# Latent attentions: scores in 64-row and 32-row products, groups of four heads, three pairs of lag, eight probability buffers

## The chip, the core and the metric

The kernel runs on one core of a Trainium2 chip. The metric is the device time of one execution in microseconds (us), as the median of several executions. One further execution was taken with the hardware profiler; all rows below come from it.

## What is computed

The kernel computes two transformer blocks in a row (512 positions, width 1024, float32). The change touches one part of each: an attention with low-rank ("latent") queries and keys, 8 heads. Each head's query and key have 96 features: 64 that are not rotated and 32 that are rotated by position. The rotated 32 features of the key are the same for all heads. In the first block (`dsa`) the mask comes from a selection of the 128 best keys of each query, made by the first block's index scores; in the second (`mla`) it is plainly causal. Cut to what matters:

```python
q_nope, q_rope = q[..., :64], rope(q[..., 64:], pos)          # 8 heads each
k = concat([k_nope, broadcast_to(k_rope, (B, S, 8, 32))], -1)  # one k_rope for all heads
s = einsum('bqhd,bkhd->bhqk', q, k) * 96 ** -0.5               # d = 64 + 32
s = where(mask, s, -inf)
p = softmax(s, axis=-1)
out = einsum('bhqk,bkhd->bqhd', p, v)                          # v: 64 features a head
```

## The kernel before, in words

The kernel is written for the five engines by hand: each stage is a block in which every engine runs its own list of instructions in order, and semaphores order them among each other. A stage ends when all engines have come to its end, and the next begins then. Nothing of a later stage's arithmetic runs in an earlier one; some DMAs do.

Around each latent attention the stages are, in order:

1. `stage_turn` "lat": the latents (positions on the partitions) are turned by TensorE so that features lie on the partitions.
2. `stage_project` "uq1" / "uq2": four products give the queries (two halves of 384 columns, 4 heads of 96 each) and the keys and values. ScalarE (in the second block ScalarE and VectorE in turn, by tiles of 128 positions) stores each tile from PSUM (line 1303, 1316); then VectorE rotates the query parts (lines 1262 to 1268), and GpSimd copies the rotated key part into all 8 heads' keys (line 1328). In the first block VectorE also works off rounds of the selection here and in the attention that follows (`selection.rounds`, lines 1817 and 1818: one round is a maximum of 8, a match load and a match and replace).
3. `stage_turn` "dsaqk" / "mlaqk": 16 jobs (8 heads of q, 8 of k), each of four transposes of a 128 x 96 tile on TensorE (line 1617) into one PSUM bank of 96 partitions, stored by ScalarE (even jobs, line 1625) and VectorE (odd jobs, line 1634).
4. `stage_attention_pairs` with 32 items, 4 tiles of 128 queries times 8 heads, taken in 16 pairs. Tile i sees (i + 1) x 128 keys, so the pairs are 128 wide four times, then 256, 384 and 512 wide, four times each. `stage_attention_pairs` also serves the dilated attention of the first block.

An item goes through these steps: score product on TensorE (`mm`, line 183; in the trace every product in float32 is two matmul records); bias and row maximum on VectorE (1740); exponential with row sum on ScalarE (1787); reciprocal on VectorE (1745); scaling on GpSimd (1776; the last two items on VectorE, 1748); transposes on TensorE (1706); copy of the turned tile by VectorE (even items, 1755) or ScalarE (odd items, 1794); product with the values on TensorE, two heads into the two halves of a bank's partitions (183); and the copy of the result by ScalarE, one for each head (1798).

TensorE's list is, for pair p:

```python
for p in range(NP + 3):
    if p < NP:
        scores(p)
    if 0 <= p - 2 < NP:
        turn(2 * p - 4)
    if p >= 3:
        values(p - 3)
    if 0 <= p - 2 < NP:
        turn(2 * p - 3)
```

So a pair's probabilities are turned two pairs after its scores, and multiplied with the values three pairs after. There are four banks for scores, two for turned tiles, two for values, and six buffers for probabilities. `beside` is called once for each pair: a round of the selection in the first block (seven rounds are left for this stage), and in the second block, after every fourth pair, a rounding and a difference of 128 x 512 (3485, 3486).

## Time and profile before

| | us |
|---|---|
| median of 3 executions | 2917.7 (2915.31 to 2919.26) |
| the profiled execution, its time | 2919.57 |
| its span in the profile | 2917.5 |
| first latent attention, score products to last copy | 687.4 to 739.0 |
| second latent attention | 1498.6 to 1549.2 |

The whole program keeps TensorE busy for 95% of the span, VectorE 69%, ScalarE 37%, GpSimd 31%. The two attentions with the stages that feed them are about 1 part in 20 of it. "Busy" time of matmuls is modelled at its end: a record lasts some 0.27 us even where the next starts 0.11 us later, so what counts is the distance from one start to the next. The clock granted to TensorE is 1.00 at 2.4 GHz and 0.50 at 1.2 GHz.

### The profile page before, as it was taken

To read this page: it belongs to the slowest core of one execution; us is meant where nothing else is said; L and a number is where in the kernel's file an instruction comes from. 1 tells how busy PE (TensorE), PEld (TensorE's weight loads), DVE (VectorE), ACT (ScalarE), POOL (GpSimd) and SP (SyncE) were. 2 spreads that over 40 slices of the span, in tenths; PEclk is the share of its full clock that TensorE was granted. 3 is DMA by queue.
4 is the path that set the end of the run, shared out by engine and by line. 5 is a ranking of instruction groups with operands and counts; after the bars stand their busy time and mean duration, and the time that the engine had idled before them with its cause. 6 is when DMAs were issued, how large, how long until landed. Compare 5 with 4: busy or idle time off the path is not lost. (4 is left out here: it accounts for less than half of the span.)

```text
span 2917.5 us, 37317 instructions
## 1 busy us (share of the span) xinstructions
PE 2782.5 (95%) x14083; PEld 2348.4 (80%) x14083; DVE 2001.5 (69%) x3492; ACT 1079.6 (37%) x1594; POOL 910.0 (31%) x600
## 2 busy tenths in 40 slices
PE   7999989988998999989988999999999999999998
PEld 6787878855787778878656899989899998998776
DVE  7864353867435763355454599897698988898877
ACT  3222233345424222242243435556333333333333
POOL 0000000043110000000032347667677777775220
PEclk9999999998999999999989999999999999999999
DMA  8964413210334963513011235666988888888994
GB/s 282 288 217 118 114 58 104 72 40 15 92 89 133 297 204 88 130 58 110 3 33 58 90 138 182 199 203 206 343 325 326 329 315 324 319 322 320 350 352 182
DMA packets 306536, 541.68 MB, mean 186 GB/s; under 512 B 19288, under 2 KB 199868, under 8 KB 288700
## 3 DMA queue, kind: packets, MB, share of 16 engines
q1 hardware_dynamic: 212704, 376.67, 38.2%
q0 software_dynamic: 36864, 134.23, 12.5%
q10 hardware_dynamic: 56796, 28.45, 3.5%
q8 instruction: 112, 1.84, 0.3%
q14 instruction: 60, 0.49, 0.1%
HBM read 498.90 MB, written 38.82 MB: 184 GB/s over the span
## 5 line engine op out<-in xcount | busy, mean ns | idle before, releaser
L183 PE MATMUL ps<-query_h_hi,expert_u_hi 128*128 128x384 f32 (+1 forms) x1152 | 398.6, 346 | 2.3 <-DVE query_h_lo L844 2.2
L183 PE MATMUL ps<-query_h_lo,expert_u_hi 128*128 128x384 f32 (+1 forms) x1152 | 394.5, 342 | 0.0
L2384 POOL TENSOR_TENSOR expert_u_lo<-feat,expert_u_hi 128x1024 fp32r<-128x1024 f32 x142 | 349.8, 2464 | 110.5 <-ACT expert_u_hi L2646 109.2
L183 PE MATMUL ps<-expert_v_hi,expert_w_hi 128*128 128x512 f32 x768 | 302.6, 394 | 10.5 <-DVE expert_w_lo L2552 7.4
L183 PE MATMUL ps<-expert_v_hi,expert_w_lo 128*128 128x512 f32 x768 | 301.1, 392 | 0.0
L183 PE MATMUL ps<-expert_v_lo,expert_w_hi 128*128 128x512 f32 x768 | 300.8, 392 | 0.0
L2557 DVE TENSOR_TENSOR expert_v_lo<-peer_s,expert_v_hi 128x1024 fp32r<-128x1024 f32 x128 | 207.1, 1618 | 122.6 <-ACT expert_v_hi L2654 121.7
L183 PE MATMUL ps<-ffn_h_hi,ffn_w_hi 128*128 128x512 f32 x704 | 279.0, 396 | 4.3 <-DVE ffn_h_lo L523 2.0
L183 PE MATMUL ps<-ffn_h_lo,ffn_w_hi 128*128 128x512 f32 x704 | 275.2, 391 | 0.0
L183 PE MATMUL ps<-ffn_h_hi,ffn_w_lo 128*128 128x512 f32 x704 | 275.1, 391 | 0.0
L246 DVE TENSOR_TENSOR ffn_w_lo<-ffn_w_raw,ffn_w_hi 128x2048 fp32r<-128x2048 f32 x64 | 146.6, 2290 | 157.5 <-ACT ffn_w_hi L230 157.5
L2668 ACT ACTIVATE tok<-ps 128x384 f32<-128x384 f32 x128 | 63.3, 495 | 469.5 <-PE ps L183 469.4
L183 PE MATMUL ps<-query_h_hi,expert_u_lo 128*128 128x384 f32 (+1 forms) x1152 | 231.2, 340 | 0.1
L183 PEld LDWEIGHTS ps<-query_h_hi,expert_u_hi 128*128 128x128 f32 x1152 | 217.0, 188 | 11.0 <-issue 2.2
L183 PEld LDWEIGHTS ps<-query_h_lo,expert_u_hi 128*128 128x128 f32 x1152 | 216.9, 188 | 7.4
L183 PEld LDWEIGHTS ps<-query_h_hi,expert_u_lo 128*128 128x128 f32 x1152 | 203.3, 188 | 5.4 <-POOL expert_u_lo L2384 0.4
L230 ACT ACTIVATE ffn_w_hi<-ffn_w_raw 128x2048 fp32r<-128x2048 f32 x64 | 122.4, 1913 | 192.9 <-PE ps L183 156.2
L1328 POOL COPY mla_k<-latents 128x256 f32<-128x256 f32 x4 | 1.4, 401 | 612.8 <-POOLq L1603 612.8
L2654 ACT ACTIVATE expert_v_hi<-peer_s 128x1024 fp32r<-128x1024 f32 x128 | 135.0, 1055 | 146.6 <-PE ps L183 146.6
L183 PEld LDWEIGHTS ps<-expert_v_hi,expert_w_hi 128*128 128x128 f32 x768 | 144.5, 188 | 52.9 <-issue 23.7
L183 PEld LDWEIGHTS ps<-expert_v_hi,expert_w_lo 128*128 128x128 f32 x768 | 144.6, 188 | 30.9
L2646 ACT ACTIVATE expert_u_hi<-feat 128x1024 fp32r<-128x1024 f32 x142 | 149.5, 1053 | 53.4 <-DMA feat<-in_expert_u_blocks 50.0
(506 smaller groups left out, 6166.6 us busy)
## 6 DMA issues: line engine op xcount, KB each, us to landing
feat<-in_expert_u_blocks SPq DMA_DIRECT2D x64, 1024.0 KB, 6.7
peer_s<-in_expert_v_blocks SPq DMA_DIRECT2D x64, 1024.0 KB, 8.9
gate_rows<-expert_gates SPq DMA_DIRECT2D x31, 768.0 KB, 11.4
ffn_w_raw<-in_w_down SPq DMA_DIRECT2D x22, 1024.0 KB, 5.0
ffn_w_raw<-in_w_gate SPq DMA_DIRECT2D x43, 512.0 KB, 7.3
ffn_w_raw<-in_w_up SPq DMA_DIRECT2D x43, 512.0 KB, 8.5
gate_rows<-in_w_mod SPq DMA_DIRECT2D x21, 1024.0 KB, 7.2
gate_rows<-in_w_ada SPq DMA_DIRECT2D x18, 1024.0 KB, 6.4
```

What stands on the lines that cost most here:

```text
L183: return nc.tensor.matmul(out, lhsT, rhs, start=start, stop=stop, skip_group_check=True)
L230: self.nc.scalar.activation(self.hi[:, j, 0:width], self.raw[:, j, 0:width], ACT.Copy).then_inc(self.hi_done, 1)
L246: self.nc.vector.tensor_tensor(self.lo[:, j, 0:width], self.raw[:, j, 0:width], self.hi[:, j, 0:width], ALU.subtract).then_inc(self.lo_don ...
L1328: nc.gpsimd.tensor_copy(dst, src)
L2384: nc.gpsimd.tensor_tensor(u_lo[:, n % 2, :, :], u_raw[:, n // 2 % 2, n % 2, :, :], u_hi[:, n % 2, :, :], ALU.subtract).then_inc(u_lo_done, 1)
L2557: nc.vector.tensor_tensor(v_lo[:, m % 2, :], v_raw[m // 2 % 2][:, m % 2, :], v_hi[:, m % 2, :], ALU.subtract).then_inc(v_lo_done, 1)
L2646: nc.scalar.activation(u_hi[:, n % 2, :, :].rearrange("p k c -> p (k c)"), u_raw[:, n // 2 % 2, n % 2, :, :].rearrange("p k c -> p (k c)") ...
L2654: nc.scalar.activation(v_hi[:, m % 2, :], v_raw[m // 2 % 2][:, m % 2, :], ACT.Copy).then_inc(v_hi_done, 1)
L2668: nc.scalar.activation(slots[a % NS], b.ps[:, 6 + a % 2, 0:TD], ACT.Gelu).then_inc(gelu_done, 1)
```

## The change

In the two latent attentions the layout of queries and keys changes. The unrotated parts lie two heads to a block of 128 columns (4 blocks of q, 4 of k), the rotated parts of q four heads to a block (2 blocks), and the rotated key part four times in one block: 11 blocks, `LATENT_CHUNKS`, which are turned as 11 jobs of four 128 x 128 transposes. The stores of the queries are two copies instead of one (256 columns and 128 columns); the GpSimd copies make four heads' worth instead of eight.

The score of an item is now two products that add up in PSUM: one over 64 rows (`wide_parts`), at partitions 0 to 63 or 64 to 127 by the head, and one over 32 rows (`narrow_parts`), at one of four groups of 32 partitions. The narrow parts of four items are issued together after the second of their two pairs, and only then are the four items' scores released to VectorE.

The attention runs in a function of its own, `stage_latent_pairs`; the dilated attention keeps the old function under a new name (`stage_dilated_pairs`). In the new one the turn comes three pairs after the scores and the values four pairs after; there are eight buffers for probabilities; the result of a pair is copied in one piece by VectorE instead of in two by ScalarE; and of every four items of more than 256 keys one (n % 4 == 1) is scaled by ScalarE instead of GpSimd. VectorE's and ScalarE's lists are written for two pairs at a time, with `beside` twice at the end.

```diff
+def stage_latent_pairs(nc, b, tag, items, scale, beside=None):
+
+    N = len(items)
+    NP = N // 2
+    LAG = 3
+    BUFS = 2 * LAG + 2
+    with ExitStack() as own:
...
+        size = [item[2].shape[-1] for item in items]
+        scaler = ["vector" if n >= N - 2 else "scalar" if n % 4 == 1 and size[n] > 256 else "pool" for n in range(N)]
+        probs = [prob[:, n % BUFS, 0:size[n]] for n in range(N)]
+
+        def scaled_count(n):
+            return scaler[:n + 1].count(scaler[n])
+
+        def score_ps(n):
+            return b.ps[:, n % 4, 0:size[n]]
+
+        def turn_ps(n):
+            return b.ps[:, 4 + n % 2, 0:size[n]]
+
+        def value_ps(p):
+            return b.ps[:, 6 + p % 2, 0:P]
+
+        with nc.Block() as block:
+            @block.tensor
+            def _(pe):
+                ident = b.const("identity")
+
+                def wide_parts(p):
+                    if p >= 2:
+                        pe.wait_ge(biased, 2 * p - 2)
+                    for n in (2 * p, 2 * p + 1):
+                        mm(nc, score_ps(n), *items[n][0], True, False)
+
+                def narrow_parts(p):
+                    for n in range(2 * p, 2 * p + 4):
+                        ins = mm(nc, score_ps(n), *items[n][1], False, True)
+                    ins.then_inc(scores_up, 1)
+
+                def turn(n):
+                    pe.wait_ge(scaled[scaler[n]], scaled_count(n))
+                    if n >= 2:
+                        pe.wait_ge(prob_out[n % 2], n // 2)
+                    for k in range(size[n] // P):
+                        ins = nc.tensor.transpose(turn_ps(n)[:, k * P:(k + 1) * P], probs[n][:, k * P:(k + 1) * P], ident)
+                    ins.then_inc(prob_up, 1)
+
+                def values(p):
+                    pe.wait_ge(prob_out[0], p + 1)
+                    pe.wait_ge(prob_out[1], p + 1)
+                    if p >= 2:
+                        pe.wait_ge(value_out, p - 1)
+                    for k in range(size[2 * p] // P):
+                        for n in (2 * p, 2 * p + 1):
+                            at = DV * (n % 2)
+                            ins = mm(nc, value_ps(p)[at:at + DV, :], items[n][3][k], prob_t[:, n % 4, k * P:(k + 1) * P],
+                                     k == 0, k == size[n] // P - 1)
+                    ins.then_inc(values_up, 1)
+
+                for p in range(NP + LAG + 1):
+                    if p < NP:
+                        wide_parts(p)
+                        if p % 2:
+                            narrow_parts(p - 1)
+                    if 0 <= p - LAG < NP:
+                        turn(2 * (p - LAG))
+                    if p > LAG:
+                        values(p - LAG - 1)
+                    if 0 <= p - LAG < NP:
+                        turn(2 * (p - LAG) + 1)
+
+            @block.vector
+            def _(dve):
+                def bias_and_max(n):
+                    dve.wait_ge(scores_up, n // 4 + 1)
+                    if n >= 2:
+                        dve.wait_ge(exp_done, n - 1)
+                    nc.vector.tensor_tensor_reduce(neg[:, n % 2, 0:size[n]], score_ps(n), items[n][2], -scale, 3e38,
+                                                   ALU.add, ALU.min, neg_max[:, n:n + 1]).then_inc(biased, 1)
+
+                def invert(n):
+                    dve.wait_ge(exp_done, n + 1)
+                    nc.vector.reciprocal(inverse[:, n:n + 1], total[:, n:n + 1]).then_inc(inverted, 1)
+                    if scaler[n] == "vector":
+                        dve.wait_ge(inverted, n + 1)
+                        nc.vector.tensor_scalar(probs[n], probs[n], inverse[:, n:n + 1], None,
+                                                ALU.mult).then_inc(scaled["vector"], 1)
+
+                def turned_out(n):
+                    dve.wait_ge(prob_up, n + 1)
+                    if n >= 4:
+                        dve.wait_ge(values_up, n // 2 - 1)
+                    nc.vector.tensor_copy(prob_t[:, n % 4, 0:size[n]], turn_ps(n)).then_inc(prob_out[0], 1)
+
+                def values_out(p):
+                    dve.wait_ge(values_up, p + 1)
+                    nc.vector.tensor_copy(items[2 * p][4], value_ps(p)).then_inc(value_out, 1)
+
+                for p in range(0, NP + LAG + 1, 2):
+                    if 0 <= p - LAG < NP:
+                        turned_out(2 * (p - LAG))
+                    if 2 <= p <= NP:
+                        invert(2 * p - 2)
+                        invert(2 * p - 1)
+                    if p > LAG:
+                        values_out(p - LAG - 1)
+                    if p < NP:
+                        bias_and_max(2 * p)
+                        bias_and_max(2 * p + 1)
+                    if 0 <= p + 1 - LAG < NP:
+                        turned_out(2 * (p + 1 - LAG))
+                    if p < NP:
+                        bias_and_max(2 * p + 2)
+                        invert(2 * p)
+                        invert(2 * p + 1)
+                    if p >= LAG:
+                        values_out(p - LAG)
+                    if p < NP:
+                        bias_and_max(2 * p + 3)
+                    if beside:
+                        beside(dve, p)
+                        beside(dve, p + 1)
+
+            @block.gpsimd
+            def _(pool):
+                for n in range(N):
+                    if scaler[n] == "pool":
+                        pool.wait_ge(inverted, n + 1)
+                        nc.gpsimd.tensor_scalar(probs[n], probs[n], inverse[:, n:n + 1], None,
+                                                ALU.mult).then_inc(scaled["pool"], 1)
+
+            @block.scalar
+            def _(act):
+                def exponent(n):
+                    act.wait_ge(biased, n + 1)
+                    if n >= BUFS:
+                        act.wait_ge(prob_up, n - BUFS + 1)
+                    nc.scalar.activation(probs[n], neg[:, n % 2, 0:size[n]], ACT.Exp, bias=neg_max[:, n:n + 1],
+                                         scale=-1.0, accum_out=total[:, n:n + 1]).then_inc(exp_done, 1)
+
+                def scale_by_inverse(n):
+                    act.wait_ge(inverted, n + 1)
+                    nc.scalar.activation(probs[n], probs[n], ACT.Copy, scale=inverse[:, n:n + 1]).then_inc(scaled["scalar"], 1)
+
+                def turned_out(n):
+                    act.wait_ge(prob_up, n + 1)
+                    if n >= 4:
+                        act.wait_ge(values_up, n // 2 - 1)
+                    nc.scalar.activation(prob_t[:, n % 4, 0:size[n]], turn_ps(n), ACT.Copy).then_inc(prob_out[1], 1)
+
+                for p in range(0, NP + LAG + 1, 2):
+                    if 0 <= p - LAG < NP:
+                        turned_out(2 * (p - LAG) + 1)
+                    if 2 <= p <= NP and scaler[2 * p - 3] == "scalar":
+                        scale_by_inverse(2 * p - 3)
+                    if p < NP:
+                        exponent(2 * p)
+                    if 0 <= p + 1 - LAG < NP:
+                        turned_out(2 * (p + 1 - LAG) + 1)
+                    if p < NP:
+                        for n in range(2 * p + 1, 2 * p + 4):
+                            exponent(n)
...
         with ExitStack() as dsa:
-            q_t = dsa.enter_context(nc.sbuf_tensor("dsa_q_t", [DQ, HEADS, S], F32))
-            k_t = dsa.enter_context(nc.sbuf_tensor("dsa_k_t", [DQ, HEADS, S], F32))
+            heads_t = dsa.enter_context(nc.sbuf_tensor("dsa_heads_t", [P, LATENT_CHUNKS, S], F32))
             v = dsa.enter_context(nc.sbuf_tensor("dsa_v", [P, TT, HEADS * DV], F32))
             with ExitStack() as prep:
                 lat_t = prep.enter_context(nc.sbuf_tensor("lat_t", [P, 5, S], F32))
-                q = prep.enter_context(nc.sbuf_tensor("dsa_q", [P, TT, HEADS * DQ], F32))
-                kk = prep.enter_context(nc.sbuf_tensor("dsa_k", [P, TT, HEADS * DQ], F32))
+                heads = prep.enter_context(nc.sbuf_tensor("dsa_heads", [P, TT, LATENT_CHUNKS * P], F32))
                 gq, gkv = VEC_AT["g_cq"], VEC_AT["g_ckv"]
                 w_uq = d["w_uq"].rearrange("a k h c -> (a k) (h c)")
                 w_uk = d["w_uk"].rearrange("a k h c -> (a k) (h c)")
@@ -3330,31 +3510,19 @@
                 def from_kv(k, i):
                     return lat_t[:, 3 + k, i * P:(i + 1) * P]
 
-                jobs = [(w_uq[:, n * 384:n * 384 + 384], 3, from_q,
-                         lambda i, ps, n=n: [(q[:, i, n * 384:n * 384 + 384], ps)]) for n in range(2)]
-                jobs.append((w_uk, 2, from_kv,
-                             lambda i, ps: [(cols3(kk, i, 0, HEADS, DQ)[:, :, 0:NOPE],
-                                             ps.rearrange("p (h c) -> p h c", c=NOPE))]))
+                jobs = [(w_uq[:, n * 384:n * 384 + 384], 3, from_q, latent_query_stores(heads, n)) for n in range(2)]
+                jobs.append((w_uk, 2, from_kv, lambda i, ps: [(heads[:, i, 6 * P:10 * P], ps)]))
                 jobs.append((w_uv, 2, from_kv, lambda i, ps: [(v[:, i, :], ps)]))
-                ropes = []
-                for n in range(2):
-                    ropes += job_ropes(b, n, q, 384 * n, 384 // DQ, 0, None, DQ, NOPE, ROPE_A // 2, 0)
-                copies = [(cols3(kk, i, 0, HEADS, DQ)[:, :, NOPE:DQ],
-                           lat[:, i, C_KR:C_KR + ROPE_A].unsqueeze(1).to_broadcast([P, HEADS, ROPE_A])) for i in range(TT)]
-                stage_project(nc, b, "uq1", jobs, weights, ropes, copies, lambda dve, n: selection.rounds(dve, (4, 4, 5, 3, 0)[n + 1]), range(TT))
-                jobs = []
-                for src, dst in ((q, q_t), (kk, k_t)):
-                    jobs += [(lambda i, h=h, src=src: src[:, i, h * DQ:(h + 1) * DQ], DQ, dst[:, h, :], None)
-                             for h in range(HEADS)]
+                stage_project(nc, b, "uq1", jobs, weights, latent_query_ropes(b, heads, 0), latent_key_copies(heads, lat, C_KR), lambda dve, n: selection.rounds(dve, (4, 4, 5, 3, 0)[n + 1]), range(TT))
                 w_gates = d["w_in"].rearrange("a (k p) n -> p (a k) n", p=P)
-                stage_turn(nc, b, "dsaqk", jobs, lambda sp: sp.dma_start(
+                stage_turn(nc, b, "dsaqk", latent_head_jobs(heads, heads_t), lambda sp: sp.dma_start(
                     b.rows[:, 0, :].rearrange("p (k n) -> p k n", k=DC),
                     w_gates[:, :, C_GATE:C_GATE + P]).then_inc(gate_first_in, 16))
-            def oa(part, k, i):
+            def oa(k, i):
                 at = at_of[k] + i * P if k < 3 else last_at[i]
-                return words[part:part + DV, at:at + P]
-
-            latent_pairs(nc, b, "dsa", q_t, k_t, v,
+                return words[:, at:at + P]
+
+            latent_pairs(nc, b, "dsa", heads_t, v,
                          lambda i: score[:, i, 0:(i + 1) * P] if i else b.const("causal_bias"), oa,
                          lambda dve, p: selection.rounds(dve, 1))
...
-def latent_pairs(nc, b, tag, q_t, k_t, v, bias, o_t, beside=None):
+def latent_pairs(nc, b, tag, heads_t, v, bias, o_t, beside=None):
+    q_wide, q_narrow, k_wide, k_narrow = (heads_t[:, c0:c1, :] for c0, c1 in ((0, 4), (4, 6), (6, 10), (10, 11)))
     items = []
     for i in range(TT):
+        w = (i + 1) * P
         for h in range(HEADS):
-            w = (i + 1) * P
-            at = DV * (h % 2)
-            items.append(([(0, w, q_t[:, h, i * P:w], k_t[:, h, 0:w])], bias(i),
-                          [v[:, k, h * DV:(h + 1) * DV] for k in range(i + 1)], o_t(at, h // 2, i)))
-    stage_attention_pairs(nc, b, tag, items, S, DQ ** -0.5, beside=beside)
+            wide = slice(NOPE * (h % 2), NOPE * (h % 2 + 1))
+            narrow = slice(ROPE_A * (h % 4), ROPE_A * (h % 4 + 1))
+            items.append(((q_wide[wide, h // 2, i * P:w], k_wide[wide, h // 2, 0:w]),
+                          (q_narrow[narrow, h // 4, i * P:w], k_narrow[narrow, 0, 0:w]), bias(i),
+                          [v[:, k, h * DV:(h + 1) * DV] for k in range(i + 1)], o_t(h // 2, i)))
+    stage_latent_pairs(nc, b, tag, items, DQ ** -0.5, beside)
+def latent_head_jobs(heads, heads_t):
+    return [(lambda i, c=c: heads[:, i, c * P:(c + 1) * P], P, heads_t[:, c, :], None) for c in range(LATENT_CHUNKS)]
+def latent_query_stores(heads, n):
+    def stores(i, ps):
+        ps3 = ps.rearrange("p (h c) -> p h c", c=DQ)
+        return [(cols3(heads, i, n * 4 * NOPE, 4, NOPE), ps3[:, :, 0:NOPE]),
+                (cols3(heads, i, 4 * P + n * P, 4, ROPE_A), ps3[:, :, NOPE:DQ])]
+    return stores
+def latent_query_ropes(b, heads, pos):
+    return [r for n in range(2) for r in job_ropes(b, n, heads, (4 + n) * P, 4, pos, None, ROPE_A, 0, ROPE_A // 2, 0)]
+def latent_key_copies(heads, lat, at):
+    return [(cols3(heads, i, 10 * P, 4, ROPE_A), lat[:, i, at:at + ROPE_A].unsqueeze(1).to_broadcast([P, 4, ROPE_A]))
+            for i in range(TT)]
...
```

The second block is changed in the same way (`mla_heads_t`, `split_kv` storing the keys at `6 * P + 4 * n * NOPE`, `latent_query_stores`, `latent_query_ropes`, `latent_key_copies`, `latent_head_jobs`).

## Rows read from the trace of the kernel before

**Rows 1.** Stretches of the second attention: length, busy time (records) of each engine, clock.

```profile
core 0: us, PE busy (x) PEld busy (x) DVE busy (x) ACT busy (x) POOL busy (x), PEclk, DMA share, GB/s
1498.00:1549.00 51.00, 46.59 (x304) 30.62 (x304) 30.20 (x124) 34.34 (x113) 32.41 (x30) 0.87 0.01 2
1500.00:1501.00 1.00, 0.60 (x4) 0.41 (x4) 0.49 (x5) 0.90 (x5) 0.02 (x1) 0.83 0.00 0
1514.00:1515.00 1.00, 1.00 (x6) 0.78 (x6) 0.00 (x0) 0.82 (x4) 0.88 (x1) 0.84 0.00 0
```

**Rows 2.** Timeline of TensorE in the second attention: start, duration, line, operands, records.

```profile
1528.39 0.49 PE L1706 MATMUL ps<-consts,mla_prob 128*128 128x128 f32 x3
...
1529.62 0.55 PE L1706 MATMUL ps<-consts,mla_prob 128*128 128x128 f32 x3
1530.01 1.88 PE L183 MATMUL ps<-mla_k_t,mla_q_t 96*128 96x512 f32 x4
1531.73 0.49 PE L1706 MATMUL ps<-consts,mla_prob 128*128 128x128 f32 x3
```

**Rows 3.** Groups by line and shape, second attention: busy us, mean ns, idle before.

```profile
L1706 PE MATMUL ps<-consts,mla_prob 128*128 128x128 f32 x80 | 16.7, 308 | 2.5 <-POOL mla_prob L1776 1.5 <-DVE mla_prob_t L1755 0.9
...
L1776 POOL TENSOR_SCALAR mla_prob<-mla_prob,mla_inverse 128x512 f32<-128x512 f32 x6 | 9.5, 1592 | 1.5 <-DVE mla_inverse L1745 1.5
...
L1798 ACT ACTIVATE tok<-ps 64x128 f32<-64x128 f32 x32 | 8.5, 266 | 1.2 <-PE ps L183 0.8
...
L1787 ACT ACTIVATE mla_prob<-mla_neg,mla_neg_max 128x512 f32<-128x512 f32 x8 | 5.8, 722 | 3.8 <-DVE mla_neg_max L1740 3.8
```

**Rows 4.** Timeline of TensorE in the dilated attention (64-row score products).

```profile
610.62 0.87 PE L1706 MATMUL ps<-consts,dil_prob 128*128 128x128 f32 x6
611.42 1.57 PE L183 MATMUL ps<-dil_qk_t 64*128 64x512 f32 x12
```

**Rows 5.** Timeline of TensorE in the retention stage (64-row products).

```profile
1442.19 1.77 PE L183 MATMUL ps<-ret_q_t,ret_k_t 64*128 64x512 f32 x8
1443.89 1.09 PE L183 MATMUL ps<-consts,ret_root 128*64 128x128 f32 x16
```

**Rows 6.** Timeline of TensorE in the first attention, clock 0.50.

```profile
702.68 0.70 PE L183 MATMUL ps<-dsa_prob_t,dsa_v 128*64 128x128 f32 x4
703.31 0.69 PE L1706 MATMUL ps<-consts,dsa_prob 128*128 128x128 f32 x2
```

**Rows 7.** Timeline of VectorE in the first attention, pairs 128 wide.

```profile
692.08 0.29 DVE L1740 CUSTOM_DVE_ANT_0 dsa_neg<-ps,consts 128x128 f32<-128x128 f32 x1
...
692.83 0.68 DVE L1817 MAX8 idx_best<-tok 128x8 f32<-128x512 f32 x1
...
694.34 0.29 DVE L1740 CUSTOM_DVE_ANT_0 dsa_neg<-ps,consts 128x128 f32<-128x128 f32 x1
```

**Rows 8.** Timeline of TensorE: transposes of the keys, first scores of either attention.

```profile
682.66 3.66 PE L1617 MATMUL ps<-consts,dsa_k 128*96 128x128 f32 x32
687.36 0.91 PE L183 MATMUL ps<-dsa_k_t,dsa_q_t 96*128 96x128 f32 x6 [1.04 <-PEq L1603]
...
1498.61 1.13 PE L183 MATMUL ps<-mla_k_t,mla_q_t 96*128 96x128 f32 x8 [1.92 <-PEq L3475]
```

**Rows 9.** Timeline: first and last pair's bias from 384 wide on, last copy.

```profile
708.10 0.56 DVE L1740 CUSTOM_DVE_ANT_0 dsa_neg<-ps,tok 128x384 f32<-128x384 f32 x1 [1.14 <-PE ps L183]
...
729.28 0.69 DVE L1740 CUSTOM_DVE_ANT_0 dsa_neg<-ps,tok 128x512 f32<-128x512 f32 x1 [1.52 <-PE ps L183]
...
738.40 0.57 ACT L1798 ACTIVATE tok<-ps 64x128 f32<-64x128 f32 x2 [0.78 <-PE ps L183]
...
1517.77 0.54 DVE L1740 CUSTOM_DVE_ANT_0 mla_neg<-ps,mla_bias 128x384 f32<-128x384 f32 x1
...
1538.81 0.69 DVE L1740 CUSTOM_DVE_ANT_0 mla_neg<-ps,mla_bias 128x512 f32<-128x512 f32 x1 [1.52 <-PE ps L183]
...
1548.67 0.57 ACT L1798 ACTIVATE tok<-ps 64x128 f32<-64x128 f32 x2 [0.78 <-PE ps L183]
```

**Rows 10.** Group by line and shape: store of the first block's queries.

```profile
L1303 ACT ACTIVATE dsa_q<-ps 128x384 f32<-128x384 f32 x8 | 3.9, 491 | 13.2 <-PE ps L183 13.2
```

49 lines of the change are left out of this document (26 added, 23 removed).

## The prediction

> **What bounds the kernel now.** I read the stretches first, then the timeline of one pair on each engine, then the groups with their waits. In the second attention TensorE is busy 46.6 of 51 us, the others 30 to 34 [rows 1]. Within a 512-wide pair TensorE has no gap: from 1528.39 to 1531.73 are 3.34 us [rows 2]. That is the unit of the whole argument, so take it apart. 32 transposes take 3.66 us, less the 0.27 that the last one's record lasts: 0.109 us a transpose, which is also the pace of any 128-column pass [rows 8]. The four records of a 512-wide pair of scores take 1.72 us, 0.43 each [rows 2]. Three transposes twice are 0.65, the 12 value records two abreast are 6 x 0.109 = 0.65, the scores 1.72: 3.03. The missing 0.31 are the two changes between 128-column transposes and 64-column value products, 0.15 each. Between transposes and 96-row scores nothing is missing: from 1529.62 to 1530.01 are 0.39 us for three transposes (0.33), and the 0.06 are the slow start after the values.
>
> TensorE waits for GpSimd and VectorE only 2.5 us in all for its transposes, near both ends of the stage [rows 3]. So three pairs of lag, eight buffers and the help for GpSimd have at most these 2.5 us a stage to win; GpSimd's 1.59 us per 512-wide item [rows 3], two of them a pair, stay below 3.34. The clock is at 0.50 from about 1500.7 to 1514.3, where it changes within the two short stretches [rows 1]; the first attention does the same. There a pass costs 0.213 instead of 0.109. In the first attention VectorE is a second bound while selection rounds last: 692.08 to 694.34, 2.26 us a pair, of which 1.51 are the round [rows 7].
>
> **Score products.** In units of k = width / 128, a pair's scores cost 0.43k us before. Afterwards the wide part of a pair goes two abreast, 0.213k, and the narrow parts of four items four abreast, 0.213k for two pairs. That two 64-row products run abreast is seen: 12 records (1536 columns, twice) in 1.57 us less 0.16, where one after the other they would be 12 passes worth 2.6 us [rows 4]. Four abreast is seen nowhere; bounds: 0.213k (all four) and 0.43k (two and two). I take the first, as the two-abreast rows reach nearly the ideal. Over a stage the sum of k is 40 pairs' worth: 17.2 us before, 8.6 + 4.3 = 12.9 after, so -4.3 at 2.4 GHz.
>
> **Changes of tiling.** This is the price. Six transposes before the 64-row products take 0.80 us from start to start [rows 4]; 0.65 are theirs, 0.06 the start after values, 0.09 the wait before the next kind begins. The 64-row group in the retention stage, passes of 512, 512, 384 and 384 columns abreast, is worth 1.49 and takes 1.70 [rows 5]: 0.21 more, a slow first pass of 0.11 and 0.09 on leaving. With 0.06 for the first transpose after it, a visit to row tiles costs 0.09 + 0.11 + 0.09 + 0.06 = 0.35 us. The 96-row scores paid nothing. Per two pairs the new list makes two visits (wide; wide and narrow) and one change from 64 to 32 rows inside the second. No row shows that one: bounds 0 and 0.20 (0.09 + 0.11), I take 0.20, the nearest kind. Sum 0.9 us per two pairs, 7.2 us a stage. At 1.2 GHz a change between values and transposes costs 0.63 - 0.43 = 0.20 [rows 6], so I scale by a third.
>
> The Trainium skill ("TensorEngine Tiling (Array Packing)", Key Properties) says that changing the tiling mode, not just the tile, drains TensorE. The trace agrees, with the 0.09 us before and behind every such group. Going by that rule alone, with no slow start, the changes would be 5 x 0.09 instead of 0.9 us per two pairs and the forecast some 7 us lower.
>
> So TensorE's stream at full clock grows, by 7.2 - 4.3 = 2.9 us a stage; per two pairs by 0.69 (128 wide), 0.47, 0.26 and 0.05 (512).
>
> **The stage in three stretches.** Call TV the turns and values of a pair, 0.218(k' + k'') + 0.45, and W and N a wide or narrow run, 0.213k + 0.20 (k' is the width three pairs back, k'' four; at 1.2 GHz 0.43(k' + k'') + 0.6 and 0.43k + 0.3). From one release of four scores to the next are 2TV + 2W + N.
>
> First scores to the first 384-wide bias. Before: 708.10 - 687.36 = 20.7 and 1517.77 - 1498.61 = 19.2 [rows 8, 9]. After, second block: 0.95 to the first release; 3.7 to the second (VectorE and ScalarE chain, then W and N); then with the low clock 5.5, 6.35, and 4.6 as it rises: 21.1, +1.9. After, first block: VectorE decides. Its loop of two pairs is 4 x 0.2 biases, 0.3 reciprocals, 0.4 copies, 0.4 for the new value copies, 3.02 for two rounds, and near 1 us in which it waits for the second exponential, as ScalarE's list puts a copy between the first and the second. From loop to loop: 0.95, 5.05, 5.85, 6.4, 5.1: 23.3, +2.6. Before, one round lay behind each pair and hid the exponentials.
>
> From there to the last release. Before, seven pairs: 21.2 and 21.0 [rows 9]. After, three loops: 5.2 + 6.45 + 6.7 = 18.3.
>
> Last release to the end. Before: 738.97 - 729.28 = 9.7 and 1549.24 - 1538.81 = 10.4 [rows 9], with three pairs' turns to do. After, four items are released together and four pairs' turns (2.0 us each) are left. Laid out with 0.75 for a bias, 0.91 for exponential and sum (0.72 [rows 3] and its read-out), 0.7 for a copy: the last bias ends at 5.05, the last exponential at 6.0; item 27's copy waits behind it on ScalarE till 6.6, and item 29's scaling, now ScalarE's, till 7.3; turn of 29 at 7.9, of 30 at 8.4, of 31 at 10.2, last values at 11.6, last copy at 13.0. In the second block VectorE's rounding pair (1.8 us) lies before it: 14.2. Queued behind ScalarE's waiting items here are the turned copies, for which TensorE waits.
>
> Sum of the attentions: 23.3 + 18.3 + 13.0 = 54.6 against 51.6, and 21.1 + 18.3 + 14.2 = 53.6 against 50.6: +3.0 each.
>
> **Turns before the attention.** 64 transposes become 44; 128 x 128 ones keep the pace of 0.109 (it goes by the 128 columns of the identity). 20 x 0.109 = 2.2 us less, twice: -4.4. The 11 stores of 0.6 to 0.7 us, on two engines, keep up with 0.44 a job.
>
> **Stores and copies.** The query store, 0.49 us [rows 10], becomes two, some 0.38 + 0.27 (128 columns take ScalarE 0.266 [rows 3]): +0.16. In the first block ScalarE waits for TensorE 13.2 us there [rows 10], and only the wait of the first rotation grows: +0.2. In the second the last two tiles' stores stand before rotations on a full VectorE: +0.3. Bounds for both: 0 (all hidden) and 8 x 0.16 = 1.3. GpSimd's copies are hidden, in either form. The value copy moves from ScalarE (2 x 0.266) to VectorE, 0.28 by the 128-wide turned copies: hidden where TensorE is the bound, counted above where VectorE is. ScalarE's new scalings, four a stage, 0.6 to 0.7 each, fit (ScalarE loses 8.5 us of value copies [rows 3]) save in the tail.
>
> **Sum.** +6.0 - 4.4 + 0.5 = +2.1 us. The profiled execution took 2919.57 (span 2917.5 and 2.1 around it); it would be 2921.7. It lies 1.9 above the median of the runs, to which I add the same: 2917.7 + 2.1 = 2919.8, say 2920. For this forecast by itself I hold 2915 to 2925. No change that can be told is within 0.2%, 5.8 us.
>
> **Rivals.**
>
> *The changes of tiling are cheap, and it gets faster* (0.15). If weight loads cover the slow starts and 64 to 32 rows needs no drain, a loop pays 0.35 instead of 0.9: -4.4 a stage, and at the tail, with TensorE ahead, perhaps 1 less. 2920 - 9 - 2 = 2909. For it: in the long 64-row groups most weight loads are hidden. Against it: both 64-row rows show the loss. It decides below about 0.4 us a loop.
>
> *Release by fours becomes a chain* (0.14). At 384 and 512 wide the last bias of a four comes 4.1 to 4.4 us after the release, plus W and N 6.2 to 6.5 us, hardly under TensorE's 6.5 to 6.7. If handing over costs 0.1 us more at each of six steps, the loop is 0.4 us longer, eight times in two stages: +6, 2926. For it: VectorE already waits for ScalarE in the narrow pairs. Against: at low clock TensorE's stream is far longer than the chain.
>
> *Four narrow products do not go four abreast* (0.09). Then N doubles: +4.3 a stage, 2928.6. The Trainium skill ("TensorE: Matmul & The Clock Gate", Measured speedup vs the span model) gives 3.07 instead of 4 for four row tiles. By that figure, as an estimate, it would be 1.3 us more a stage. No row here bears on it.
>
> *The low clock lasts longer* (0.06). In the first block's loops that VectorE bounds TensorE is idle for a part. If the clock rose 7 us later in each stage, half of that is lost: +7, 2927.
>
> The forecast keeps 0.56. Faster than 0.2%: the first rival and a little of the forecast, 0.17. Slower: the last three, whose times lie beyond 2923.5, with something off for smaller sizes and a little of the forecast, 0.24. The rest, 0.59, is no change. The range from 2911 to 2929 leaves out most of the first rival's lower half and the ends of the others.
>
> **What would show each step.** 44 transposes at 0.11 in each turn stage, first scores 2.2 us sooner after its start. 64-row groups of 0.2k + 0.2 us, start to start, and 32-row groups of eight records starting in fours. Attentions of 54.6 and 53.6 us. In the first block, VectorE without idle time in the rounds but a loop of about 5.9 us. At the end ScalarE's scaling of item 29 behind the exponential of 31, and a tail of 13 us. The prediction is wrong if wide to narrow costs nothing, if the clock changes at another time, or if the tail's waits fall otherwise than laid out.

## The result, and the profile after

| | before | after |
|---|---|---|
| median of 12 executions, us | 2917.65 (2913.64 to 2920.75) | 2922.38 (2919.17 to 2928.56) |
| profiled execution, us | 2919.57 | 2920.49 |
| first attention, first scores to last copy | 51.61 | 55.78 |
| second attention | 50.63 | 54.57 |

The ratio of the runs is 1.0019 with a 95% interval of 1.0012 to 1.0027: 3.5 to 7.9 us slower, so the point lies just inside the bound of 0.2% and the interval reaches over it. The head of the page shows that TensorE still carries the kernel:

```profile
span 2918.4 us, 37465 instructions
...
PE 2779.9 (95%) x14171; PEld 2334.9 (80%) x14171; DVE 2004.8 (69%) x3522; ACT 1067.0 (37%) x1546; POOL 898.1 (31%) x592
```

TensorE's timeline at the turns and the first scores of both blocks (it answers to [rows 8]):

```profile
674.86 7.12 PE L1617 MATMUL ps<-consts,dsa_heads 128*128 128x128 f32 x44 [5.19 <-PEq L1274]
682.91 0.71 PE L183 MATMUL ps<-dsa_heads_t 64*128 64x128 f32 x8 [0.94 <-PEq L1603]
...
1491.12 5.00 PE L1617 MATMUL ps<-consts,mla_heads 128*128 128x128 f32 x44 [1.11 <-PEq L1274]
1497.93 1.15 PE L183 MATMUL ps<-mla_heads_t 64*128 64x128 f32 x16 [1.81 <-PEq L3656]
```

44 transposes, at 0.109 us each in the second block. From the first turn to the first scores are 8.05 and 6.81 us, where there were 10.40 and 9.09: 2.3 us less each. The windows of the two attentions, cut where the granted clock changes (compare [rows 1]), columns as there:

```profile
682.92:686.06 3.14, 1.84 (x22) 1.34 (x24) 1.47 (x11) 1.50 (x7) 0.48 (x1) 1.00 0.01 3
686.06:706.54 20.48, 18.88 (x90) 8.68 (x88) 17.43 (x68) 7.79 (x31) 9.73 (x14) 0.50 0.01 1
706.54:726.79 20.25, 20.25 (x154) 9.94 (x154) 12.19 (x53) 12.73 (x34) 12.97 (x11) 1.00 0.00 1
726.79:738.70 11.91, 9.69 (x108) 7.38 (x107) 7.60 (x23) 5.92 (x13) 2.49 (x2) 1.00 0.01 2
...
1497.93:1501.84 3.91, 2.39 (x32) 1.75 (x32) 1.61 (x12) 3.12 (x9) 1.24 (x3) 1.00 0.00 2
1501.84:1518.91 17.07, 17.07 (x82) 7.73 (x74) 9.63 (x50) 7.53 (x29) 9.74 (x12) 0.50 0.00 1
1518.91:1539.63 20.72, 20.72 (x159) 10.14 (x156) 13.16 (x53) 12.72 (x34) 12.96 (x11) 1.00 0.01 2
1539.63:1552.50 12.87, 9.64 (x108) 7.38 (x108) 8.56 (x25) 5.92 (x13) 2.50 (x2) 1.00 0.01 1
```

The clock column says 0.50 (1.2 GHz) for 20.5 us in the first attention and 17.1 in the second. In the kernel before the same windows of the second attention are:

```profile
1498.61:1500.66 2.05, 1.84 (x12) 1.46 (x12) 0.66 (x5) 2.04 (x5) 0.00 (x0) 1.00 0.04 8
1500.66:1514.32 13.66, 12.57 (x46) 8.12 (x47) 6.81 (x43) 8.62 (x36) 8.53 (x12) 0.50 0.00 1
1514.32:1538.81 24.49, 24.49 (x162) 15.30 (x161) 16.24 (x60) 18.71 (x59) 20.19 (x17) 1.00 0.00 1
```

13.7 us, and the same in its first attention. After the change TensorE waits for the last time at 689.43 us in the first attention, and at 1501.09 in the second; from there to the first 384-wide bias it has no gap over 0.05 us, so in those loops it is the bound, mostly at the low clock:

```profile
689.43 1.23 PE L183 MATMUL ps<-dsa_heads_t 64*128 64x256 f32 x4 [1.57 <-DVE dsa_neg_max L1893]
```

Now TensorE's timeline over a loop of two 512-wide pairs after the change (it answers to [rows 2]):

```profile
1534.55 1.13 PE L183 MATMUL ps<-mla_heads_t 64*128 64x512 f32 x4
1535.61 0.55 PE L1860 MATMUL ps<-consts,mla_prob 128*128 128x128 f32 x3
1536.09 0.88 PE L183 MATMUL ps<-mla_prob_t,mla_v 128*64 128x128 f32 x12
1536.89 0.55 PE L1860 MATMUL ps<-consts,mla_prob 128*128 128x128 f32 x3
1537.37 2.20 PE L183 MATMUL ps<-mla_heads_t 64*128 64x512 f32 x12
1539.51 0.44 PE L1860 MATMUL ps<-consts,mla_prob 128*128 128x128 f32 x2
```

No gap. The four wide records take 1.06 us from start to start. The 12 records of 1537.37 are a wide and a narrow run, 2.14 us, so the narrow one, eight records, takes 1.08: four 32-row products cost what two 64-row ones do, and the change from 64 to 32 rows costs the same 0.2 us as entering row tiles. The Trainium skill ("TensorE: Matmul & The Clock Gate", Measured speedup vs the span model) has 3.07 instead of 4 for four row tiles; this trace has 4, once the 0.2 us of entering is taken off (four products one after the other would be 4 x 0.86 = 3.44 us by the 0.43 us a record of [rows 2]; 3.44 over 1.08, with the entering, is 3.2).

ScalarE's and VectorE's timelines at the end of the first attention (they answer to [rows 9]):

```profile
731.05 0.72 ACT L1953 ACTIVATE dsa_prob<-dsa_neg,dsa_neg_max 128x512 f32<-128x512 f32 x1 [0.32 <-DVE dsa_neg_max L1893]
...
731.77 0.57 ACT L1964 ACTIVATE dsa_prob_t<-ps 128x512 f32<-128x512 f32 x1
732.25 0.71 ACT L1958 ACTIVATE dsa_prob<-dsa_prob,dsa_inverse 128x512 f32<-128x512 f32 x1
...
738.40 0.29 DVE L1912 COPY tok<-ps 128x128 f32<-128x128 f32 x1 [2.12 <-PE ps L183]
```

The scaling of item 29 (line 1958) stands behind the exponential of item 31 and a turned copy, as laid out.

### The profile page after: what moved, and what is told of

It is laid out like the page before. It is cut to its first block and busy times, and to the rows that moved or that the text cites. A ratio compares the mean times of both kernels' runs of the same rounds, so it can differ in the third digit from the quotient of the medians.

```text
span 2918.4 us, 37465 instructions
## 1 busy us (share of the span) xinstructions
PE 2779.9 (95%) x14171; PEld 2334.9 (80%) x14171; DVE 2004.8 (69%) x3522; ACT 1067.0 (37%) x1546; POOL 898.1 (31%) x592
## 5 line engine op out<-in xcount | busy, mean ns | idle before, releaser
L183 PEld LDWEIGHTS ps<-expert_v_lo,expert_w_hi 128*128 128x128 f32 x768 | 145.1, 189 | 27.2
```

The source lines that it names most:

```text
L183: return nc.tensor.matmul(out, lhsT, rhs, start=start, stop=stop, skip_group_check=True)
```

## Experiments

Twelve runs, named in the table by what was changed. The table has the three stretches of each attention in the profiled executions, by VectorE's biases: first scores to the first 384-wide bias, from there to the bias of item 28, and from there to the end; then the total and how long the clock was at 0.50 inside. (By the bias of item 30, before's last pair released, its last two stretches are the 21.2 and 9.7, 21.0 and 10.4 of the prediction.) The ratio is to the kernel before on the same chip.

| run | first attention | low | second attention | low | median us | ratio (95%) |
|---|---|---|---|---|---|---|
| before | 20.7 + 17.6 + 13.2 = 51.6 | 13.7 | 19.2 + 17.5 + 14.0 = 50.6 | 13.7 | | |
| after | 25.5 + 18.4 + 11.9 = 55.8 | 20.5 | 23.3 + 18.4 + 12.9 = 54.6 | 17.1 | 2922.4 | 1.0019 (1.0012 to 1.0027) |
| 96 rows, by four | 24.7 + 18.3 + 11.8 = 54.8 | 20.5 | 22.2 + 18.3 + 12.8 = 53.4 | 17.1 | 2925.4 | 1.0021 (1.0012 to 1.0030) |
| 96 rows, by pair | 22.4 + 17.6 + 13.5 = 53.5 | 10.2 | 19.7 + 16.9 + 14.5 = 51.0 | 13.7 | 2925.4 | 1.0017 (1.0009 to 1.0026) |
| before, lag 3 | 21.3 + 17.4 + 15.3 = 53.9 | 17.1 | 17.8 + 17.2 + 16.2 = 51.2 | 13.7 | 2922.5 | 1.0012 (1.0004 to 1.0021) |
| tiles, old order | 32.5 + 26.0 + 13.5 = 72.0 | 30.7 | 31.0 + 29.1 + 13.4 = 73.5 | 37.5 | 2958.6 | 1.0138 (1.0124 to 1.0153) |
| one visit | 25.3 + 19.4 + 11.9 = 56.6 | 20.5 | 20.6 + 19.4 + 12.9 = 52.9 | 10.2 | 2921.6 | 1.0009 (1.0000 to 1.0018) |
| after, dummies | 26.9 + 18.8 + 11.9 = 57.7 | 17.1 | 20.6 + 18.4 + 12.9 = 51.9 | 6.8 | 2922.1 | 1.0012 (1.0004 to 1.0021) |
| before, dummies | 20.2 + 17.6 + 13.2 = 51.1 | 6.8 | 14.7 + 17.6 + 14.0 = 46.3 | 0 | 2917.9 | 1.0000 (0.9991 to 1.0010) |
| rounds between | 26.3 + 18.8 + 11.9 = 57.0 | 23.9 | 23.3 + 18.4 + 12.9 = 54.6 | 17.1 | 2923.0 | 1.0013 (1.0004 to 1.0022) |
| before, values by two | 18.8 + 18.2 + 13.2 = 50.2 | 6.8 | 16.5 + 17.4 + 13.2 = 47.1 | 6.8 | 2909.8 | 0.9971 (0.9961 to 0.9981) |
| after, values by two | 23.7 + 19.3 + 12.0 = 55.0 | 17.1 | 21.5 + 19.3 + 13.0 = 53.8 | 13.7 | 2922.0 | 1.0015 (1.0006 to 1.0024) |
| after, values by two, behind the release | 25.4 + 19.2 + 13.1 = 57.6 | 20.5 | 22.2 + 19.2 + 13.7 = 55.1 | 17.1 | 2922.6 | 1.0013 (1.0004 to 1.0022) |
| before, values by two, another chip | 18.8 + 18.2 + 13.2 = 50.2 | 6.8 | 16.4 + 17.4 + 13.2 = 46.9 | 6.8 | 2916.6 (one execution) | |

**1. 96-row scores in the new attention, released by fours.** Only the row tiles, and with them the new layout, are taken back. Shortened:

```diff
-for n in (2 * p, 2 * p + 1): mm(nc, score_ps(n), *items[n][0], True, False)   # 64 rows
-for n in range(2 * p, 2 * p + 4): ins = mm(..., *items[n][1], False, True)    # 32 rows
+for n in (2 * p, 2 * p + 1): ins = mm(nc, score_ps(n), *items[n][0], True, True)  # 96 rows
+if p % 2: ins.then_inc(scores_up, 1)
```

> The changed kernel with the scores put back: 16 jobs of 96 features in the turn stages and one 96-row product per item, but everything else of the new attention stays (release by fours, three pairs of lag, eight buffers, value copies on VectorE, one scaling in four on ScalarE). If the changes of tiling are what lengthens the attentions (my step: 0.9 us per two pairs against 0.21k saved), the stretch to the first 384-wide bias falls from 25.5 and 23.3 us to about 24 and 21, the middle stretch from 18.4 to 18.0, the tail stays at 11.9 and 12.9: attentions of about 53.9 and 52, turn stages 2.3 us longer each, total about 2922, as with the change. If the new order alone is to blame (rival), the attentions stay at 55.8 and 54.6 and the total is near 2927.

At equal low clock the attentions are 1.0 and 1.2 us shorter than after's, where I had expected 1.9 and 2.6, and in the turn stages 3.0 and 2.3 us come back (in the first the clock is also low for 5.9 us instead of 4.4). So the row tiles themselves cost about 1.1 us an attention; the rest of the +4 lies in the order.

**2. Row tiles with before's lists**, lag and buffers, still released by fours.

> The other half: the 64- and 32-row scores with their layout, released by fours because they must be, but the lists of before: two pairs of lag, six buffers, all scaling but the last two on GpSimd, value copies in two on ScalarE, one selection round behind each pair. If tiling costs what I worked out, the middle stretch stays near 18.4 us and the first stretch near 24 and 23; the tail should be shorter than 11.9 and 12.9 by 1 to 2 us, as ScalarE has no scaling in it. Total 2919 to 2922. If the new order is to blame (rival), the attentions come back to 51 to 52 us each and the total, with the shorter turns, is near 2914.

Much worse, and the 2919 to 2922 that I expected were far off. Part of it is a low clock of 30.7 and 37.5 us, but the middle stretch of the first attention runs at full clock and is still 7.6 us longer than after's. TensorE and VectorE in the first attention, 384-wide scores:

```profile
717.35 0.44 PE L1860 MATMUL ps<-consts,dsa_prob 128*128 128x128 f32 x2 [1.78 <-POOL dsa_prob L1928]
...
715.64 0.56 DVE L1893 CUSTOM_DVE_ANT_0 dsa_neg<-ps,tok 128x384 f32<-128x384 f32 x1 [4.93 <-PE ps L183]
```

VectorE waits 4.9 us for four scores, then four items arrive at once, and TensorE waits 1.8 us for GpSimd's scaling. So something in the new lists makes release by fours bearable: the third pair of lag with its buffers, ScalarE's scalings, the value copies or VectorE's order. This run takes all of them back at once and doesn't say which. By themselves they gain nothing (runs 5 and 6).

**3. One visit for a loop**: the wide products of both pairs and the narrow ones together.

> The changed kernel with the wide parts of both pairs issued together right before the narrow parts, so that two pairs make one visit to row tiles instead of two. If a visit costs 0.35 us, TensorE's stream is 0.35 us shorter per two pairs (0.47 at 1.2 GHz), at most 3 us a stage; but all four banks must be free first, so where VectorE's chain decides (first block, narrow pairs) nothing is won or up to 1 us a loop is lost. Middle stretch 17.5 to 18.4. Rival, release by fours is a tight chain: every loop grows by 0.3 to 0.6 us, middle stretch 19 to 20, total 2926 or more.

The visit is saved but the middle is 1.0 us longer, as the rival had it, because TensorE has to wait for all four biases (0.23 us in the 512-wide loop) and for turned copies (0.23). The second attention is 1.7 us shorter all the same, with the low clock at 10.2 instead of 17.1 us. Here the clock fell 0.7 us after the first scores, in after's second attention 3.9 us after them.

**4. Dummy products** (12 of 128 columns) in the first loops of the changed kernel.

> The changed kernel with 12 idle-time products added on TensorE at the start of both latent attentions (identity by identity into a bank that is not yet in use, 3 before the third pair's scores, 3 before the fourth's, 6 before the fifth's); their results are thrown away. It tests the low clock: it was at 0.50 for 20.5 and 17.1 us in the changed kernel and for 13.7 in the one before. If the gaps at the start bring it down and the extra 3.4 to 6.8 us of it are the part that my sum missed (2.2 us in each first stretch), the granted clock stays at 1.00 and the first stretch of the second block falls from 23.3 to 18 or 19 us, of the first block, where VectorE is near its bound, from 25.5 to 22 or 23; total about 2915. Rival: the clock falls all the same, or is not what holds the stage, and nothing changes (within 1 us, or 1 to 2 us longer for the added products).

The clock did not stay at 1.00, and the kernel did not come to 2915. But in the second attention the low clock lasts 6.8 us instead of 17.1, and the first stretch is 20.6 instead of 23.3 us:

```profile
1503.03:1503.92 0.89, 0.89 (x16) 0.77 (x16) 0.00 (x0) 0.89 (x1) 0.00 (x0) 1.00 0.00 0
1503.92:1510.75 6.83, 6.83 (x42) 5.49 (x39) 2.38 (x18) 2.92 (x13) 2.34 (x4) 0.50 0.00 1
1510.75:1523.65 12.90, 12.82 (x97) 6.68 (x97) 9.40 (x46) 7.00 (x27) 9.29 (x11) 1.00 0.01 1
```

In the first it falls all the same, some 7 us later, where the loops are wider, and the attention takes 1.9 us more. In the second attention the shorter low clock is worth 2.7 us, after what the dummies cost. That the dummies alone shortened it is not shown: the clock fell 0.9 us after the first scores here, and run 3, where it fell as early, came to the same 20.6 us without dummies (with one visit a loop).

**5. 96-row scores, released by pair** in the new lists (run 1 with `scores_up` raised for each pair).

> The 96-row score products of before in the changed attention (three pairs wait, eight buffers, its lists and its scalings), each pair of scores now released by itself; the four-item release of the run before it is the only other difference. The run with release by fours took 54.8 us in the first and 53.4 us in the second attention, against 51.6 and 50.6 before. If release by fours costs those 3 us, both attentions come down to 51 to 52 us and the kernel, at before's turn stages, stands at before's time within 1.5 us. If the cost sits in the lists (two pairs to a loop, the copy between the first and second exponential, the scalings on ScalarE) and in a clock that stays low longer with them, the attentions stay within 1 us of 54.8 and 53.4 and the kernel at +5 us.

1.4 and 2.4 us shorter than run 1, all of it in the first stretch: release by fours costs that, together with the longer low clock that came with it (20.5 against 10.2 us, 17.1 against 13.7). The second attention comes to 51.0, the first stays at 53.5, and the kernel did not come down (1.0017, some +5 us by the ratio, of which the attentions explain 2.2). Half of my expectation held.

**6. Before with lag 3 and eight buffers alone.** Shortened:

```diff
-    if 0 <= p - 2 < NP: turn(2 * p - 4)
-    if p >= 3: values(p - 3)
+    if 0 <= p - 3 < NP: turn(2 * p - 6)
+    if p >= 4: values(p - 4)
```

> The kernel before with one part alone: in the two latent attentions three pairs wait instead of two, and there are eight buffers instead of six. The old lists, 96-row products and release by pairs stay. The prediction says that TensorE waits only 2.5 us a stage for its transposes, so no more than 2.5 us a stage can come of it, and the tail grows by one pair's turns and values that no longer lie behind scores (up to 2 us): from -3 to +4 us for the kernel. If the third pair of lag is itself a cost, the first stretch or the tail is longer by over 1 us in each attention and the middle is the same 21 us.

+2.3 and +0.5 us. By the bias of item 30 the tail goes from 9.7 and 10.4 to 11.9 and 12.8: one more pair of turns and values has no scores in front of it. In the second attention the first stretch gives 1.4 back.

**7. Before with the values of two pairs in one visit**, and six turned buffers.

```diff
-                    if p >= 3:
-                        values(p - 3)
+                    for q in ready(p):   # odd p from 5: p-4 and p-3; even p: none; p = 3 and the last three: p-3
+                        values(q)
```

> The kernel before with the value products of two pairs in one visit, and six buffers for turned probabilities instead of four; scores, release and lag are before's. The prediction prices the two changes between 128-column transposes and 64-column value products at 0.31 us a pair. Six pairs lose theirs: -1.9 us a stage at full clock, -3.5 to -4.5 us for the kernel. If the 0.31 us is not the price of the change of tiling (but of the wait for the copy of the turned item, say), the time is the same within 1 us. A rival in which the later values delay the buffers gives a middle stretch longer than 21.2 us.

The best kernel of the study: 7.8 us below before's 2917.7 and 9 below the 2918.8 that before took beside it. In the second attention:

```profile
1493.20:1495.72 2.52, 1.84 (x12) 1.46 (x12) 1.13 (x10) 2.41 (x6) 0.14 (x1) 1.00 0.02 7
1495.72:1502.55 6.83, 6.22 (x21) 4.57 (x22) 4.00 (x25) 4.31 (x20) 4.91 (x8) 0.50 0.00 1
1502.55:1509.74 7.19, 6.71 (x46) 4.47 (x45) 4.98 (x23) 6.42 (x26) 5.99 (x7) 1.00 0.00 0
1509.74:1529.68 19.94, 19.90 (x129) 12.03 (x128) 13.15 (x51) 15.88 (x48) 16.65 (x14) 1.00 0.00 1
```

The price of a visit can be read at full clock from one cycle of two pairs in the second attention, from the scores at 1518.76 to those at 1525.17:

```profile
1518.76 1.88 PE L183 MATMUL ps<-mla_k_t,mla_q_t 96*128 96x512 f32 x4
...
1523.32 1.53 PE L183 MATMUL ps<-mla_prob_t,mla_v 128*64 128x128 f32 x24
...
1525.17 1.88 PE L183 MATMUL ps<-mla_k_t,mla_q_t 96*128 96x512 f32 x4
```

6.41 us, where two pairs with the same work took 2 x 3.34 = 6.68 before [rows 2]: 0.27 less, for a price of 0.31. Over a stage little of that is left. From the first 384-wide bias to the last release the second attention takes 19.94 us instead of 21.0 and the first 20.8 instead of 21.2, but each holds one pair's value products less (0.65 us), which now come behind the last release. From the first 384-wide bias to the end the first attention is 0.5 us longer and the second 1.0 us shorter. So of the 5.0 us that the attentions gain, 4.5 lie in the first stretches, which fall by 1.9 and 2.6 us with 6.8 us of low clock instead of 13.7. The expected 1.9 us a stage from visits saved did not come; most of the gain goes with the clock.

**8. A selection round between the two pairs' biases** in the changed kernel.

> The changed kernel with the first of the two selection rounds (in the second attention, the roundings) of a loop moved between the biases of its two pairs, as a round lay behind each pair before. The prediction says that VectorE bounds the first block, with about 1 us a loop of waiting for the second exponential. If so the first stretch of the first attention falls by 2 to 4 us from 25.5, and the kernel by as much. If the low clock alone sets that stretch, it stays within 0.7 us of 25.5. A rival: the moved round delays the third and fourth exponential, so that TensorE waits for turned probabilities, and the stretch grows.

The first stretch grows, 26.3 instead of 25.5 us, with the clock low for 23.9 us. Moving VectorE's round wins nothing there. Whether the later exponentials or the clock made it longer, this run doesn't separate.

**9. Dummy products in the kernel before.**

> The kernel before with 12 dummy products of 128 columns on TensorE near the start of each latent attention (2, 8 and 2 behind the second, third and fourth pair of scores), where TensorE is idle between the first pairs. It is a test of what the low clock costs: the value products by two left all else alone and yet the clock was low for 6.8 instead of 13.65 us in each attention, which fits the 5 us that it gained beyond the 4 expected. If the idle time of the first pairs is what starts the long low stretch, the stretch is shorter or absent here and each attention 2 to 5 us shorter, less 1 us for the dummies. If the stretch comes anyway or only later, as with the dummies in the changed kernel, the attentions stay within 1.5 us of 51.6 and 50.6.

The clock doesn't fall in the second attention at all, and it takes 46.3 instead of 50.6 us:

```profile
1497.31:1512.04 14.73, 14.29 (x102) 11.13 (x102) 10.10 (x57) 13.10 (x49) 11.06 (x14) 1.00 0.00 1
1512.04:1533.22 21.18, 21.18 (x142) 13.09 (x141) 13.68 (x53) 16.19 (x49) 17.63 (x14) 1.00 0.01 2
1533.22:1543.64 10.42, 7.68 (x88) 5.71 (x86) 6.18 (x15) 5.17 (x15) 3.69 (x3) 1.00 0.01 2
```

Yet the kernel's median doesn't move. In the profiled execution it is 8.2 us ahead of before at 1787 us and 1.6 at the end: what was won is lost again in the expert stages: TensorE's lead falls from 8.2 to 4.5 us around 1820 us of before's time, and to some 1.6 us between 2065 and 2090. The clock is at 0.50 from 1813 to 1817 and from 2076 to 2079 us of this run; I can't show that this is all of it.

**10 and 11. Values by two in the changed kernel**, first in the half of the loop that has no narrow products, then behind the release.

> The changed kernel with the value products of two pairs in one visit, six buffers for turned probabilities, so each loop of two pairs has one pair of changes between transposes and 64-column products less. By the price of 0.31 us that is -0.3 us in each of six loops at full clock, -1.9 us a stage and -3.5 to -4.5 us for the kernel: about 2918. If what the same edit gained in the kernel before (9 us) is a property of the edit and not of the clock's stretches, it is 2913. If the loop of 384 and 512 columns is bound by the chain of biases and exponentials behind the release by fours, the middle stretch stays at 18.4 us and only the first stretch gains.

> The changed kernel with the values of two pairs in one visit as in the run before it, but in the other half of the loop: behind the release of the four scores, where TensorE otherwise has nothing in front of the next wide products but its wait for the first two biases. In the run before, TensorE waited 0.62 us a loop there for VectorE and the middle stretch was 19.3 us. If that wait is the whole reason why the edit gained nothing, the middle stretch is 17.5 to 17.9 us in both attentions (18.4 less 0.3 a loop of two pairs), the attentions are 1.5 to 2.5 us shorter than the changed kernel's 55.8 and 54.6, and the kernel is at 2917 to 2919. If the whole loop is bound by the chain of four biases and exponentials, the middle stays at 18.4 or more wherever the values lie.

Both gain nothing. TensorE in the second attention, run 10 and then run 11, and ScalarE in run 11:

```profile
1531.59 1.13 PE L183 MATMUL ps<-mla_heads_t 64*128 64x512 f32 x4 [0.62 <-DVE mla_neg_max L1899]
```

```profile
1540.12 2.20 PE L183 MATMUL ps<-mla_heads_t 64*128 64x512 f32 x12 [0.60 <-DVE mla_neg_max L1899]
...
1537.69 0.49 ACT L1970 ACTIVATE mla_prob_t<-ps 128x384 f32<-128x384 f32 x1 [0.84 <-PE ps L1866]
1538.07 0.71 ACT L1959 ACTIVATE mla_prob<-mla_neg,mla_neg_max 128x512 f32<-128x512 f32 x1
```

In run 10 the wide products wait for the first two biases behind a release, with only turns ahead of them. In run 11 those are covered, but ScalarE's turned copy stands between the first and the second exponential, waits 0.84 us for a turn that TensorE now does late, and the fourth bias is late. My theory for run 11 (that the wait is only one of place) fell: the loop of `after` has no gap, but each shift tried here opened one.

**12. Values by two in before once more**, one execution on another chip.

> The kernel before with the values of two pairs in one visit once more, one look on another chip, for the granted clock: in its first profile the clock was low for 6.8 us in each attention instead of 13.65. If that belongs to the order of the work, the same stretches come again, the attentions take 50.2 and 47.1 us within 0.5 us, and the time is 2908 to 2913 us. If it was chance, the stretches are 10 us or longer in at least one of them and the attentions nearer 51.6 - 2 and 50.6 - 2.

2916.6 us in that one execution, outside the 2908 to 2913 that I expected. The attentions are 50.2 and 46.9 us, and the low stretches 6.8 us each, as in run 7. In before the clock falls 4.35 and 2.05 us after the first scores and stays low for 13.7; here it falls 4.40 and 2.10 us after them and stays low for 6.8. So the length belongs to the order of the work, and the attentions' 5 us with it. The rest doesn't: against the profile of before, this execution gains 3.0 us in all, with 5.2 in the attentions, and run 7's gains 11.1. Run 7's execution is 1.6 us ahead of before's at the first scores of the first attention and 5.4 at those of the second, of which the first attention made 1.4. In stages that the edit doesn't touch, its clock is low for 3.4 us instead of 10.2 around 1300 us, 6.8 instead of 10.2 around 1460, and 3.4 instead of 10.2 between the second attention and 1610. How much of the remaining 4 of run 7's 9 us is the edit's stays open.

## Why the prediction was right, and where it was off

It was 2920 with a range of 2911 to 2929, and "no change" the likeliest; measured are 2922.4 and 1.0019. The medians moved by +4.7, where the sum was +2.1. The stages touched moved by +3.2 in the profile: +8.1 in the attentions, -4.6 in the turns, -0.3 in the stores' stages. The profiled execution as a whole moved by only +0.9, because stages that the change doesn't touch moved too: the turn of the latents in the first block begins 2.2 us earlier after the dilated attention (636.32 for 638.48), with a low stretch before it of 6.8 instead of 13.7 us.

That the sum came within 1.1 us of these +3.2 is partly luck, as its errors cancel: the first stretches took 2.2 us more than forecast each, the tails 1.1 and 1.3 less, the stores 0.8 less.

*Turns: right.* -4.4 forecast, -2.35 and -2.28 measured, at 0.109 us a transpose.

*Tiling changes: right for each, smaller in effect.* 0.2 us a run and 0.2 for 64 to 32 rows came as taken. The first rival (cheap changes) and the third (no four abreast) are out. But a stream longer by 2.9 us a stage made the attentions only 1.0 and 1.2 us longer (run 1): over the first three loops `after` and run 1 differ by 0.3 us at most, since TensorE waits for VectorE in them (at one place 1.57 us in after's first attention, 1.93 in run 1's).

*Stores: right in being small.* From the first product of the queries to the first turn are 34.67 us in the first block where there were 34.57, and 20.44 in the second where there were 20.87: +0.1 and -0.4, for +0.2 and +0.3. The second has 3.9 us of low clock in it instead of 4.7, which alone can be worth the 0.4.

*Middle stretch: right*, 18.4 for 18.3.

*First stretch: the low clock was mis-sized.* The loops of the second block took 1.22, 2.96, 5.62, 6.35 and 7.14 us from first scores to the 384-wide bias; I had 0.95, 3.7, 5.5, 6.35 and 4.6. The first block: 1.2, 4.8, 5.6, 6.4 and 7.5 for 0.95, 5.05, 5.85, 6.4 and 5.1. All but the last are within 0.8, and the last one is where I let the clock rise ("and 4.6 as it rises"). It stayed low: of the last loops 4.8 us in the second block and 5.6 in the first are at 0.50, and as TensorE has no gap there, half of that is lost by estimate, 2.4 and 2.8 us; the loops are 2.5 and 2.4 us over. That is the fourth rival, at 2.2 us a stage instead of 3.5. Run 4 bears it out in the second attention: with a short low stretch it is 20.6, near the 21.1 forecast. For the first attention no run shows it; it rests on the trace.

*Tail: 1.1 and 1.3 too long.* The order was right, the length not: the first two biases start 0.62 us apart, where I laid out 0.75, and the fourth ended 4.2 us behind the release instead of 5.05.

*Second rival (release by fours becomes a chain): partly right, in another place.* It costs 1.4 and 2.4 us (run 5 against run 1), with the longer low clock in them, in the first stretch and not as gaps at 384 and 512 columns. There the chain is just under TensorE's stream, as runs 3, 10 and 11 show: each of their shifts opens waits of 0.2 to 0.7 us.

Laid out by the runs, the attentions' +4.2 and +3.9 us are: lag 3 +2.3 and +0.5 (run 6 against before); new lists and help for GpSimd -0.5 and -0.2 (run 5 against 6); release by fours +1.4 and +2.4 (run 1 against 5); row tiles +1.0 and +1.2 (after against run 1). Against it stand -4.6 us in the turn stages. These are differences of single profiled executions with low stretches of different length (10.2 to 20.5 us), so a part of each term can be the clock's.

## What to carry to other kernels

Row tiles save TensorE's columns, but each entry, and each change between 64 and 32 rows, costs 0.2 us, and here two visits for two pairs cost more than the products abreast saved; the release that the tiles bring with them (four items at once) cost more still, with the low clock in it. Changes of tiling that are there already can be saved for little: two pairs' value products side by side took 0.27 us off a cycle of 6.7. But look at where a gain lies before you explain it: of the 5 us that this edit gained in the attentions, 4.5 lay in the stretches where the clock rose sooner, and in the changed kernel the same edit left the time where it was.

## What the runs showed of the chip

How long the clock stays low after a sparse start depends on the order of the work: 13.7 us before, 17.1 and 20.5 after, 6.8 with values by two (the same on two chips, and with the fall as long after the first scores as in before), none in the second attention of before with 12 dummy products, where that was worth 4.3 us. In the second attention of runs 3 and 4 the clock also fell earlier than in after (0.7 and 0.9 us after the first scores for 3.9), so there the moment of the fall may have its part; no run separates the two. And a gain of this size inside a kernel need not reach its end: run 9 was 8.2 us ahead at 1787 of 2917 us and had the same median as before.
